# A gated convolution layer whose first two token tiles are interleaved by channel block, with modulation products spread from block 4 on

### What does this kernel compute?

```python
def modulated_norm(x, g, shift, scale):
    return rmsnorm(x, g) * (1.0 + scale[:, None, :]) + shift[:, None, :]

def short_conv_layer(x, c, mod_w, mod_b, norm_g, w_in, conv_w, w_out):
    shift, scale, gate = modulation(c, mod_w, mod_b, 3)      # silu(c) @ mod_w + mod_b
    h = modulated_norm(x, norm_g, shift, scale)
    proj = h @ w_in                                          # 1024 -> 4 * 1024
    b_gate, c_gate, u, z = jnp.split(proj, 4, axis=-1)
    y = b_gate * causal_dwconv(c_gate * u, conv_w)           # 3 taps along the sequence
    y = y * jax.nn.silu(z)
    return x + gate[:, None, :] * (y @ w_out)
# then one stick-breaking attention layer (16 heads of 64, its own k/v, q/z
# projections and modulation) and a last rmsnorm; sequence 2048, width 1024
```

### Which lines change?

The blocks of token tiles 0 and 1 are interleaved by channel block (the list CONV), so that one weight chunk serves both; tiles 2 and 3 follow as before. Token tile 1 is loaded ahead of the shift's chunks, tile 2 at chunk 24. wA[1] is asked for once modulation chunk 11 has landed, together with wA[2] (before: once token tile 0 had, and wA[2] after chunk 7), and the others one at a time. Tile 1 is normalized in the middle of the shift's products. Two of the four groups of block 1 stand ahead of the first bias matmuls. The modulation products start at block 4, three or four a block until 11, none at 12 and up to three a block after; 44 chunks instead of 36 use the six buffers. The output sums of tile 0 move from blocks 10 to 13 (two each) to blocks 13 to 15 (3, 3, 2). y gets 16 slots instead of 14; the two more lie in shbc, which is written at block 22. Waits follow the new order.

```diff
-NSTG, XSTG = 6, 36
+NSTG, XSTG = 6, 44
-NY, NSQ = 14, 4
+NSQ = 4
-REDUCES = {8: 4, 9: 4, 10: 4, 11: 4, 12: 4, 13: 3, 15: 3, 16: 3, 17: 4, 18: 4, 19: 4, 20: 4, 21: 3}
-OUTS = {8 * tt + k0 + i: (tt, 2 * i, 2 * i + 2) for tt, k0 in ((0, 10), (1, 9), (2, 9)) for i in range(4)}
+CONV = [(0, 0), (1, 0), (0, 1), (0, 2), (1, 1), (0, 3), (1, 2), (0, 4), (1, 3), (0, 5), (0, 6), (1, 4), (0, 7), (1, 5), (1, 6), (1, 7)]
+CONV += [(tt, j) for tt in (2, 3) for j in range(8)]
+KOF = {tj: k for k, tj in enumerate(CONV)}
+KEND = [KOF[(tt, 7)] + 1 for tt in range(NTT)]
+FIRST_K = [min(KOF[(tt, j)] for tt in range(NTT)) for j in range(8)]
+YSLOT = {(tt, j): KOF[(tt, j)] for tt in range(2) for j in range(8)}
+YSLOT.update({(2, j): YSLOT[(0, j)] for j in range(8)})
+YSLOT.update({(3, j): YSLOT[(1, j)] if j < 6 else YSLOT[(0, j - 6)] for j in range(8)})
+Y_FREE = [0] * 16 + [8] * 8 + [16] * 6 + [24] * 2
+REDUCES = {4: 3, 5: 3, 6: 3, 7: 3, 8: 3, 9: 4, 10: 4, 11: 4, 13: 2, 14: 2, 15: 3, 16: 3, 17: 3, 18: 3, 19: 2, 20: 2, 21: 1}
+OUTS = {13: (0, 0, 3), 14: (0, 3, 6), 15: (0, 6, 8)}
+OUTS.update({8 * tt + 9 + i: (tt, 2 * i, 2 * i + 2) for tt in (1, 2) for i in range(4)})
-SQUARES = {1: 3, 2: 11, 3: 19, 4: 22, 5: 25, 6: 29}
-
-LOADS = {0: (3, 4), 1: (5,), 2: (6, 7)}
-NORMALIZE = {6: 1, 14: 2, 22: 3}
+SQUARES = {2: 9, 3: 19, 4: 22, 5: 25, 6: 29}
+
+LOADS = {0: (3,), 1: (4,), 3: (5,), 4: (6,), 6: (7,)}
+WO_LOAD = 8
+NORMALIZE = {12: 2, 22: 3}
...
@@ pool @@
             load(wA_d, 0, WCH(0), s_w[0])
-            w.wait_ge(s_x[0], 16)
+            w.wait_ge(s_m[buf_of(11)], 16 * nth_of[11])
             load(wA_d, 1, WCH(1), s_w[1])
-
-            w.wait_ge(s_m[buf_of(7)], 16 * nth_of[7])
             load(wA_d, 2, WCH(2), s_w[2])
...
-                if k == 3:
+                if k == WO_LOAD:
                     for j in range(8):
                         e.dma_start(out=WO(j), in_=wAo_d[j]).then_inc(s_wo[j], 16)
@@ sync @@
             for i in range(64):
-                if i == 16:
+                if i == 8:
                     x_in(1)
-                    w.wait_ge(s_w[6], 32)
-                elif i == 21:
+                elif i == 16:
+                    w.wait_ge(s_w[3], 32)
+                elif i == 24:
                     x_in(2)
-                if XSTG <= i < XSTG + 2:
-                    w.wait_ge(s_red, XSTG)
-                elif i >= XSTG:
-                    w.wait_ge(s_red, i - 1)
-                elif i >= NSTG:
-                    w.wait_ge(s_red, i - NSTG + 1)
+                if freed_at(i) > 0:
+                    w.wait_ge(s_red, freed_at(i))
@@ tensor @@
             for k in range(32):
-                tt, j = k // 8, k % 8
+                tt, j = CONV[k]
...
-                if 1 <= k < 8:
+                if k > 0 and k == FIRST_K[j]:
                     prep_a(j)
-                if tt == 0:
-                    w.wait_ge(s_w[j], 32)
+                w.wait_ge(s_w[j], 32)
+                if k == 1:
+                    stats(1, range(8), sq)
                 for gi, g in enumerate(GORDER):
+                    if k == 1 and gi == 2:
+                        prep_a(0)
                     bank_emptied(w, 4 * k + gi - 6)
...
-                if k == 0:
-                    prep_a(0)
@@ scalar @@
             squares(0, range(8), sq)
             rsqrt(0, rstd[:, 0, :])
+            w.wait_ge(s_x[1], 16)
+            squares(1, range(8), sq)
+            rsqrt(1, rstd[:, 1, :])
@@ vector @@
             normalize_a(0, range(8))
-            reduce_mod(8)
+            reduce_mod(4)
+            normalize_a(1, range(8))
+            reduce_mod(4)
             add_bias(0, 1)
...
-                if k >= NY:
-                    w.wait_ge(s_oA, 8 * ((k - NY) // 8 + 1))
-                e.tensor_tensor(out=yj[:, k % NY, :], in0=acc[:, r, :], in1=szb[:, r, :], op=ALU.mult).then_inc(s_y, 1)
+                if Y_FREE[k] > 0:
+                    w.wait_ge(s_oA, Y_FREE[k])
+                e.tensor_tensor(out=Y(tt, j), in0=acc[:, r, :], in1=szb[:, r, :], op=ALU.mult).then_inc(s_y, 1)
```

More of the change, by code:

```diff
@@ L339, in build_nc @@
         bias4 = ca([8, 4], F32)
-        yj = ca([NY, TT], BF16)
+        yj = ca([14, TT], BF16)
         sq = ca([NSQ, TT], BF16)
@@ L343, in build_nc @@
         shbc = ca([8, 128], BF16)
+        ytop = shbc.rearrange("p a b -> p (a b)").rearrange("p (a b) -> p a b", a=2)
         sqF = xn[:, 0, :, :]
         rstdF = xn[:, 1, 0:4, :].rearrange("p a b -> p (a b)").bitcast(F32).rearrange("p (a b) -> p a b", a=2)
+        Y = lambda tt, j: yj[:, YSLOT[(tt, j)], :] if YSLOT[(tt, j)] < 14 else ytop[:, YSLOT[(tt, j)] - 14, :]
         WCH = lambda k: wch[:, k] if k < 2 else wchX[:, k - 2]
@@ L352, in build_nc @@
         buf_of = lambda i: i % NSTG if i < XSTG else 4 + i % 2
+        freed_at = lambda i: max([i2 + 1 for i2 in range(i) if buf_of(i2) == buf_of(i)], default=0)
         nth_of = [sum(buf_of(i2) == buf_of(i) for i2 in range(i + 1)) for i in range(64)]
@@ L466, in pool @@
                     w.wait_ge(s_rst, no + 1)
-                    w.wait_ge(s_g[3], 8 * (tt + 1))
+                    w.wait_ge(s_g[3], KEND[tt])
                     w.wait_ge(s_xa, 8 * (tt + 1))
@@ L551, in out_a @@
             def out_a(tt, jo):
-                w.wait_ge(s_y, 8 * (tt + 1))
+                w.wait_ge(s_y, KEND[tt])
                 if tt == 0 and jo == 0:
@@ L561, in out_a @@
                 for j in range(8):
-                    i = e.matmul(ps[:, 6, :], lhsT=WO(j)[:, jo * 128:(jo + 1) * 128], rhs=yj[:, (8 * tt + j) % NY, :], start=(j == 0), stop=(j == 7))
+                    i = e.matmul(ps[:, 6, :], lhsT=WO(j)[:, jo * 128:(jo + 1) * 128], rhs=Y(tt, j), start=(j == 0), stop=(j == 7))
                 i.then_inc(s_oA, 1)
@@ L785, in scalar @@
             rsqrt(0, rstd[:, 0, :])
+            w.wait_ge(s_x[1], 16)
+            squares(1, range(8), sq)
+            rsqrt(1, rstd[:, 1, :])
             for k in range(32):
-                tt, j, r = k // 8, k % 8, k % 2
+                (tt, j), r = CONV[k], k % 2
                 bank_of = lambda gi: ps[:, (4 * k + gi) % 6, :]
@@ L795, in scalar @@
                 else:
-                    w.wait_ge(s_carry, k - 7)
+                    w.wait_ge(s_carry, KOF[(tt - 1, j)] + 1)
                 if k >= 2:
@@ L1030, in between @@
                     reduce_mod((more + 1) // 2 if last else more // 2)
-                if tt == 0:
+                if k == FIRST_K[j]:
                     w.wait_ge(s_prepA, j + 1)
```

### What does the profiler show before the change?

One profiled execution on the slowest core, in us unless ns is written; L12 is line 12 of the kernel. 1 busy time (PEld: TensorE's weight loads), 2 busy tenths in 40 slices (PEclk: granted clock), 3 DMA queues, 4 the chain that ended last, 5 costly groups with the idle time before them and its releaser, 6 DMA issues.

```text
span 1136.3 us, 19272 instructions; the slowest of 8 cores (1126.1 to 1136.3 us)
## 1 busy us (share of the span) xinstructions
PE 968.2 (85%) x6112; PEld 408.5 (36%) x6112; DVE 903.7 (80%) x1531; ACT 780.4 (69%) x935; POOL 99.9 (9%) x111
## 2 busy tenths in 40 slices
PE   0379979899899877888998988989989999888886
PEld 0035434334344444323333433433334334332222
DVE  0553778788556555999999999999999999978886
ACT  0225414326545326899999999998999998976783
POOL 0023201111165000000000000000000000000000
PEclk9989989989999989999999999999999999999998
DMA  8979973565040012020001020020020020102013
GB/s 207 223 180 173 233 229 121 160 193 158 0 75 1 1 19 38 1 38 1 2 3 36 2 35 4 1 38 1 2 38 1 1 39 1 20 1 75 35 40 148
DMA packets 27490, 73.13 MB, mean 64 GB/s; under 512 B 2176, under 2 KB 2176, under 8 KB 27392
## 3 DMA queue, kind: packets, MB, share of 16 engines
q1 hardware_dynamic: 19904, 48.83, 13.6%
q0 software_dynamic: 7488, 23.07, 11.7%
HBM read 84.47 MB, written 8.39 MB: 82 GB/s over the span
## 4 chain that ended last, share of the span: by engine, by line
PE 48%; ACT 17%; DVE 13%; issue 13%; DMA 8%; DVEq 0%; ACTq 0%; SPq 0%
PE ps L655 11%; PE ps L617 8%; DMA xT_sb<-modT 5%; ACT scratch_sb L877 5%; PE ps L562 4%; PE ps L692 4%; PE ps L568 4%; PE ps L626 4%; ACT scratch_sb L867 4%; PE ps L723 3%; ACT scratch_sb L862 3%; DMA xn_sb<-modT 3%; PE ps L706 3%; PE ps L729 2%; PE ps L684 2%
## 5 line engine op out<-in xcount | busy, mean ns | idle before, releaser
L877 ACT ACTIVATE scratch_sb<-ps 128x2048 bf16<-128x2048 f32 (+1 forms) x160 | 274.1, 1713 | 52.1 <-PE ps L729 27.8
L617 PE MATMUL ps<-xn_sb,wch_sb 128*128 128x512 bf16 x768 | 185.1, 385 | 20.9 <-DVE scratch_sb L980 6.4
L1105 DVE TENSOR_TENSOR scratch_sb<-scratch_sb 128x2048 bf16<-128x2048 bf16 (+1 forms) x160 | 178.0, 1113 | 4.0 <-ACT scratch_sb L862 3.7
L655 PE MATMUL ps<-xn_sb,scratch_sb 128*128 128x512 bf16 x768 | 176.4, 380 | 0.0
L867 ACT ACTIVATE scratch_sb<-scratch_sb 128x1024 bf16<-128x1024 bf16 (+1 forms) x160 | 157.6, 985 | 0.0
L862 ACT ACTIVATE scratch_sb<-ps 128x1024 bf16<-128x1024 f32 (+1 forms) x160 | 151.2, 945 | 9.0 <-PE ps L692 9.0
L1089 DVE TENSOR_SCALAR scratch_sb<-scratch_sb 128x2048 bf16<-128x2048 bf16 (+1 forms) x160 | 101.7, 635 | 34.4 <-ACT scratch_sb L877 34.3
L617 PEld LDWEIGHTS ps<-xn_sb,wch_sb 128*128 128x128 bf16 x768 | 69.2, 98 | 123.7 <-issue 55.3
L692 PE MATMUL ps<-scratch_sb,cst_sb 128*128 128x512 bf16 (+1 forms) x320 | 89.5, 361 | 24.4 <-ACT scratch_sb L867 23.6
L655 PEld LDWEIGHTS ps<-xn_sb,scratch_sb 128*128 128x128 bf16 x768 | 74.8, 98 | 89.2 <-issue 1.8
L723 PE MATMUL ps<-scratch_sb 64*128 64x512 bf16 (+1 forms) x640 | 90.7, 361 | 15.1 <-ACT scratch_sb L877 15.1
(11 more groups left out here) (92 smaller groups left out, 1166.8 us busy)
## 6 DMA issues: line engine op xcount, KB each, us to landing
xn_sb<-modT SPq DMA_DIRECT2D x40, 512.0 KB, 4.3
xT_sb<-modT SPq DMA_DIRECT2D x24, 512.0 KB, 14.0
wch_sb<-wB POOLq DMA_DIRECT2D x16, 512.0 KB, 6.5
xT_sb<-xT SPq DMA_DIRECT2D x3, 2048.0 KB, 28.0
scratch_sb<-wA POOLq DMA_DIRECT2D x12, 512.0 KB, 13.7
outT<-xT_sb SPq DMA_DIRECT2D x3, 2048.0 KB, 7.2
wch_sb<-wA POOLq DMA_DIRECT2D x4, 512.0 KB, 11.8
xT_sb<-xT POOLq DMA_DIRECT2D x4, 512.0 KB, 5.7
```

What stands on the lines that cost most here:

```text
L617: m = e.matmul(bank(t), lhsT=wch[:, buf, kc, g * 128:(g + 1) * 128], rhs=xn[:, t.tt, kc, :], start=(kc == 0), stop=(kc == 7))
L655: i = e.matmul(ps[:, (4 * k + gi) % 6, :], lhsT=WCH(j)[:, kc, g * 128:(g + 1) * 128], rhs=xn[:, tt, kc, :], start=(kc == 0), stop=(kc == 7))
L877: e.activation(out=Xb[:, u % NX, :, :, c0:TT].rearrange("p a b c -> p (a b) c"), in_=ps[:, 0:4, c0:TT], func=AF.Exp, scale=0.125).then_inc ...
L1105: e.tensor_tensor(out=Xs, in0=Xs, in1=Pb[:, s % 2, None, :, c0s:TT].to_broadcast([128, 2, 2, TT - c0s]), op=ALU.mult).then_inc(s_A, 1)
```

### What were the times without the change?

| quantity | value |
|---|---|
| time, median of 3 | 1136.89 us (1136.68 to 1140.08) |
| span of the profiled execution | 1136.3 us (slowest of 8 cores; the fastest 1126.1) |
| busy: PE, DVE, ACT, POOL | 968.2, 903.7, 780.4, 99.9 us |
| 80 to 140 us (6 slices of 10 us) | PE busy throughout, DMA share 0.98 to 1.05, DVE busy 3.4 to 8.6 of each 10 us |
| 150 to 160 us | PE busy 3.25 us, DVE 9.44, DMA share 0.69 |
| 220 to 240 us | PE busy 13.57 us, DVE 15.37, DMA share 0.54 |
| 280 to 300 us | PE busy 16.78 us, DVE 16.39, DMA share 0 |

### Did it help?

Change in run time: +2.3%.

| | before | after |
|---|---|---|
| median time | 1136.8 us | 1162.4 us (1162.1 to 1163.0) |
| ratio | 1 | 1.0229, 95% interval 1.0206 to 1.0252 |
| span of the profiled execution | 1136.3 us | 1160.6 us |
| block 24 begins | 290.43 us | 314.33 us |
| from there to the end | 845.9 us | 846.3 us |

The change made the kernel 25.6 us slower. The last two lines say where: 23.9 us are lost before block 24, in the convolution layer, and nothing is lost or won behind it.

The account below looks back on a forecast made before the run. It took the convolution layer as bound in turn by DMA and VectorE's order: block 24 7 us sooner, near 283, and 1 to 2 us more behind it, so 1136.9 - 8.5 = 1128 us, 1117 to 1138 in 8 of 10 cases.

Parts of the forecast that it names:

- the sum for DMA: Convolution layer: a 0.5 MB chunk costs 1.6 us of all 16 engines, a 1 MB weight load 5.8 us.
- 15 us of stall: Blocks 4 to 11: some 15 us of TensorE stall put back, as DMA engines are full with chunks, tiles and weights.
- the later waits of 13.6 us: Output sums waiting for the residual add behind modulation products, 13.6 us in the kernel before; these largely go.
- Block 24 was to begin at 283 us: End of the stretch judged in the convolution layer: block 24 begins near 283 us, 7 us sooner than 290.43.
- The first block some 5 us sooner: Start of the convolution layer: first block some 5 us sooner, as wA's second chunk no longer shares the queues.
- half a block done ahead of the bias products: Before the bias products, half a block (3.5 us) is done; a token tile before the shift moves them from 69 to 73.
- DMA full to about 150 us, and to about 170: 35 chunks, three token tiles and eight weights fill DMA to about 150 us, output weights and eight more chunks to 170.
- TensorE alone would be at 154: Where TensorE would be without DMA's limit, at 154 us, when the DMA engines are full to about 170.
- Slower, about 1142 us: Chunks in blocks 4 to 11, in VectorE's order, hold TensorE 10 us longer than summed: about 1142 us; slower 0.14.
- 1 to 2 us more from a less loaded VectorE behind block 24: Behind block 24: a less loaded VectorE gains 1 to 2 us more, on top of 7 us before it.
- attention unchanged: Attention, behind the convolution layer, is unchanged and moves with it.

### Why was the prediction wrong?

The main cause is that modulation chunks come late over DMA in the new order, and the output sums of tile 0 then stand right behind VectorE's backlog. The modulation products of blocks 4 to 11 ask DMA for 27 chunks (13.5 MB) by the end of block 11, where there were 16 before and none ahead of block 8, in a stretch in which the 16 DMA engines were already full with weights and token tiles. VectorE executes in order, so while a chunk is late it can evict no block, and TensorE stops (20.1 us in block 8). The number that shows it: with the loads of chunks 16 to 43 left out and every product still executed, the kernel took 1134.5 us (ratio 0.9986 to before), against 1162.4 us with them (1.0229).

How much of it is the early place of the products, a second run shows: with the products back at their old blocks and the interleaving kept, the kernel took 1151.1 us (1.0126), so their early place cost some 11.5 of the 25.6 us. With the output sums of tile 0 and tile 2's normalization one block later as well, the ratio was 1.0057, so 7.8 us more were the place of these two. The last 6.5 us are open.

The step that failed is the sum for DMA: the forecast had the 16 engines run full until all was there, by about 150 and 170 us, took 15 us of stall from that, and let the later waits of 13.6 us go. Block 24 was to begin at 283 us and began at 314.3, 31 us later. An estimate from TensorE's timeline splits them: 11 us are the stall (26 instead of 15), 14 us the later waits that did not go, and the other 6 are a lower clock around block 1 and at the first output sums, and a wait of 1.2 us in block 1. Point by point:

- *The first block some 5 us sooner, and half a block done ahead of the bias products, which come at 73 us.* Measured: 8 us sooner (42.87 against 50.91) and 73.10 us. But block 2, which was to profit from the half block, began at 82.09 us against 81.58 before. The eight statistics of tile 1 (3.9 us) came in between, and the second half of block 1 took 6.20 us for 16 matmuls where a block of 32 takes 7.07 at full clock, since the granted clock was 0.67 from 60 to 80 us (0.74 before). The interleaving won nothing here.
- *DMA full to about 150 us, and to about 170, where TensorE alone would be at 154: some 15 us of stall.* That DMA bounds these blocks was right; the size was not. The forecast added up each transfer's share of 16 full engines: 35 chunks, three tiles and eight weights, by its own shares some 122 us of full engines, the rest of the 150 without a reason given. Such a sum says when the last byte may land if the queues never run dry, not when the chunk that is wanted next does. Chunk 24, the third product of block 6, landed at 146.6 us: 2 MB of token tile, asked for 0.8 us before it, stood ahead of it in its queue, and the weights took 41% of the engines' time in that stretch. Meanwhile the six buffers were all given out, so chunk 30 was asked for at 148.05 us and chunk 34, the last one for block 9, at 159.23, when the forecast had it landed. The DMA share fell to 0.72 and 0.65 from 140 to 160 us. With chunk 24 nineteen products, in blocks 6 to 11, were still to be executed, each block's behind the last one's. The five blocks 7 to 11 took VectorE 46.8 us, of which it waited only 3.2 for chunks: it worked off what had piled up, and the last product of block 11 ended at 195.3 us. TensorE lost 20.1 us in block 8, some 3.4 in short waits of blocks 9 to 11 and almost 3 to the clock, together the 26. The wait for supply and the work in order behind it add up; the forecast took the later of the two.
- *"The later waits of 13.6 us largely go."* They did not: 13.6 us again, in another place. From 60 to 300 us TensorE's wait for a residual add fell to 2.2 us, but a new wait of 11.4 us stands beside it: the first output sum of tile 0 needs block 12's product y, and it now came in block 13, right behind it (before, block 10 for a tile that ended with block 7). VectorE makes that y behind its backlog and tile 2's normalization. Moving these sums by one block brought the wait to 3.2 us and the kernel to a ratio of 1.0172, 6.5 us better. With the products at their old blocks the wait was 18.0 us, and with sums and normalization one block later the ratio went from 1.0126 to 1.0057. The old schedule had these 14 us of matmuls as filler for the blocks in which chunks were late; interleaved, tile 0 isn't finished then. That this filler is what is missed is argued from the order of the blocks; no run tried it alone.
- *Slower, about 1142 us, if the chunks in blocks 4 to 11 hold TensorE 10 us longer.* That case came in its place and near its size (26 us of stall where it had 25), and it had a chance of 0.14. The time was 20 us too low, because it too let the later waits go and had no term for the clock.
- *1 to 2 us more from a less loaded VectorE behind block 24, and attention unchanged.* From block 24 to the end it took 845.9 us before and 846.3 after: attention is unchanged, and the 1 to 2 us did not come.

Was it the order in the queue alone? No. With the tile's load moved behind chunk 35, the stall of block 8 vanished, VectorE waited 22.3 us for chunk 36 instead, and TensorE stood 23.4 us in block 11; the kernel took 1159.4 us (1.0195). In both places tried, the chunk behind the tile was late, as long as 27 products had to be done by block 11. With the products at their old blocks and the tile ahead of chunk 21, VectorE's longest wait for a chunk was 3.2 us. The Trainium skill, page "DMA: Bandwidth & Descriptors", section "Queues, rings and completion order", says that each DMA engine consumes descriptors in ring order and goes round robin between its queues. The trace agrees: the chunk behind the tile landed 37.9 us after it was asked for, 1.2 us behind the tile, in the one case and 35.6 us after, 1.3 us behind the tile, in the other.

What stays open: the last 0.57% (0.38 to 0.76) with old products and later sums, some 6.5 us. The trace of that run shows a wait of 6.6 us for statistics and one of 7.7 us for a residual add; which of them belongs to the interleaving itself was not tried. It is also not tried whether there is a place for the products, between blocks 4 and 8, that gains anything, or whether more buffers would. With the loads of these chunks left out altogether, the kernel came within 0.3% of the kernel before, so there was little to win.

### What carries over to other kernels?

Work of an engine that is idle is not free to move if what it reads comes over DMA queues that are full at that time: the DMA share of the stretch, not the engine's, says whether there is room. For a wait inside an in-order stream, write down for every consumer when its own transfer can be asked for (which buffer has to come free) and when it lands, queue by queue and with what stands ahead, and then run the stream on from there; a sum of bytes over full engines is only a lower bound. And a reordering that finishes a tile later may also take away the filler work that hung on it: look at which later waits that work used to cover, and leave a block between the last product and its first reader.

### What did the runs show of the hardware?

The granted clock fell with TensorE's stall: it was 0.59 from 130 to 140 us and 0.50, the lower of its two levels (1.2 GHz), from 140 to 150. The 16 matmuls that followed took 6.55 us against 3.6 for the same number at full clock, so the 20.1 us stall cost almost 3 us more than its length.

The weights, which GpSimd asks for and which are converted from f32 to bf16 on the way, took more of the DMA engines for a megabyte written than the plain loads. From 108 to 146 us after the change:

```profile
q1 hardware_dynamic: 2496, 5.65, 54.7%
q0 software_dynamic: 734, 2.63, 41.5%
```

A share of 54.7% of 38 us is 20.8 us for 5.65 MB, 272 GB/s; 41.5% is 15.8 us for 2.63 MB as written, 167 GB/s (twice that as read, so that for a megabyte read they took less). A 512 KB half of a weight chunk thus costs, by this estimate, as much engine time as some 0.8 MB of modulation chunks. That the conversion makes the difference was not shown by itself.
